# The gated recurrence ahead of the softmax steps, and its blocks first in the output projection

**Profile.** The page is one execution under the profiler, slowest core; times in us unless marked ns, Lnnn a source line. Parts: engine busy times, 40 slices in busy tenths (PEclk is TensorE's granted clock), DMA queues, the critical chain, the costliest instruction groups (busy, mean ns, idle before and its releaser), DMA issues.

```text
span 2393.7 us, 39354 instructions
## 1 busy us (share of the span) xinstructions
PE 2254.1 (94%) x17046; PEld 2022.7 (85%) x17046; DVE 1269.7 (53%) x1954; ACT 1077.3 (45%) x1713; POOL 54.3 (2%) x100
## 2 busy tenths in 40 slices
PE   6999989999999999989996989999999999998998
PEld 5999869998999799879995766888888886567997
DVE  3445566556555666365556326764443663455665
ACT  3444455445444554354445526552332451354544
POOL 0000100000000000000000000000000000000000
PEclk9999999999999999989998999999999999999999
DMA  8454525545554544245545121022223433203451
GB/s 315 177 193 176 224 106 218 198 165 218 188 193 168 209 187 165 106 179 195 190 159 194 71 71 53 1 106 89 88 88 119 155 131 129 100 13 138 186 194 54
DMA packets 51628, 353.60 MB, mean 148 GB/s; under 512 B 8064, under 2 KB 8448, under 8 KB 8832
## 3 DMA queue, kind: packets, MB, share of 16 engines
q1 hardware_dynamic: 47520, 346.05, 38.5%
q10 hardware_dynamic: 864, 4.63, 0.5%
q0 software_dynamic: 3072, 0.40, 0.1%
HBM read 349.61 MB, written 1.05 MB: 146 GB/s over the span
## 4 chain that ended last, share of the span: by engine, by line
PE 86%; DVE 7%; ACT 3%; DMA 1%; issue 1%; SPq 0%; POOL 0%; ACTq 0%; DVEq 0%
PE ps L784 13%; PE ps L785 13%; PE ps L786 13%; PE ps L2490 5%; PE ps L920 5%; PE ps L2491 5%; PE ps L2492 5%; PE ps L390 3%; PE ps L391 2%; PE ps L392 2%; PE ps L2220 2%; PE ps L2221 2%; PE ps L2222 2%; PE ps L1455 1%; PE ps L973 1%; PE ps L986 1%
## 5 line engine op out<-in xcount | busy, mean ns | idle before, releaser
L365 DVE TENSOR_TENSOR wl<-ring,wh 128x1024 fp32r<-128x1024 f32 x406 | 477.6, 1221 | 269.1 <-ACT wh L360 268.9
L784 PE MATMUL ps<-xs,wh 128*128 128x256 f32 x1760 | 503.8, 286 | 27.0 <-DVE wl L365 14.1
L785 PE MATMUL ps<-xs,wl 128*128 128x256 f32 x1760 | 502.1, 285 | 0.0
L786 PE MATMUL ps<-xs,wh 128*128 128x256 f32 x1760 | 501.9, 285 | 0.0
L360 ACT ACTIVATE wh<-ring 128x1024 fp32r<-128x1024 f32 x406 | 405.0, 1049 | 167.0 <-PE ps L786 127.1
L784 PEld LDWEIGHTS ps<-xs,wh 128*128 128x128 f32 x1760 | 342.1, 194 | 31.0 <-issue 21.0
L785 PEld LDWEIGHTS ps<-xs,wl 128*128 128x128 f32 x1760 | 342.3, 194 | 0.0
L786 PEld LDWEIGHTS ps<-xs,wh 128*128 128x128 f32 x1760 | 342.1, 194 | 0.0
L784 PE MATMUL ps<-hh,wh 128*128 128x256 f32 x880 | 249.2, 283 | 0.7 <-DVE hl L886 0.7
L785 PE MATMUL ps<-hh,wl 128*128 128x256 f32 x880 | 249.1, 283 | 0.0
L786 PE MATMUL ps<-hl,wh 128*128 128x256 f32 x880 | 249.1, 283 | 0.0
(11 more groups left out here) (441 smaller groups left out, 4016.7 us busy)
## 6 DMA issues: line engine op xcount, KB each, us to landing
ring<-wstream SPq DMA_DIRECT2D x329, 1024.0 KB, 4.9
ada_rows<-ada_stage POOLq DMA_DIRECT2D x96, 4.0 KB, 4.1
CN<-consts ACTq DMA_DIRECT2D x1, 1136.0 KB, 15.7
X<-xin ACTq DMA_DIRECT2D x1, 1024.0 KB, 10.6
X<-cin ACTq DMA_DIRECT2D x1, 1024.0 KB, 9.2
out<-X SPq DMA_DIRECT2D x1, 1024.0 KB, 3.9
PT__65<-pin ACTq DMA_DIRECT2D x1, 512.0 KB, 18.9
ab_w<-wab ACTq DMA_DIRECT2D x1, 512.0 KB, 3.5
```

The source lines that it names most:

```text
L365: dve.tensor_tensor(lo, tile_of(i), hi.bitcast(F32), ALU.subtract).then_inc(low_part, 1)
L784: pe.matmul(out, wh[:, w, c, :], x_hi, start=start, stop=False, skip_group_check=True)
L785: pe.matmul(out, wl[:, w, c, :], x_hi, start=False, stop=False, skip_group_check=True)
L786: return pe.matmul(out, wh[:, w, c, :], x_lo, start=False, stop=True, skip_group_check=True)
```

**Starting point.**

| what | value |
| --- | --- |
| time, median of 3 (lowest to highest) | 2394.52 us (2393.4 to 2398.42) |
| the profiled execution | 2394.99 us, span 2393.7 us |
| busy over the span: PE, PEld, DVE, ACT | 94%, 85%, 53%, 45% |
| mean granted TensorE clock | 0.975 |
| 296 to 304 us: PE, DVE, ACT busy | 4.31, 4.84, 4.87 of 8 us, clock 0.95 |
| 304 to 312 us: PE, DVE, ACT busy | 7.48, 6.60, 7.94 of 8 us, clock 0.63 |
| 312 to 320 us: PE, DVE, ACT busy | 6.20, 7.36, 4.91 of 8 us, clock 1.00 |
| 320 to 324 us: PE, DVE, ACT busy | 0.00, 3.05, 2.84 of 4 us, clock 0.95 |
| 324 to 328 us: PE, DVE, ACT busy | 3.86, 4.00, 4.00 of 4 us, clock 0.62 |
| 328 to 344 us: PE busy | 16.00 of 16 us, clock 1.00 |

**Task.**

```python
def rg_lru(x, w_a, b_a, w_x, b_x, lam):
    xb = x.reshape(*x.shape[:2], B_BLOCKS, B_BLOCK)
    r = jax.nn.sigmoid(jnp.einsum('bshi,hij->bshj', xb, w_a).reshape(x.shape) + b_a)
    i = jax.nn.sigmoid(jnp.einsum('bshi,hij->bshj', xb, w_x).reshape(x.shape) + b_x)
    log_a = (-RG_C * r * jax.nn.softplus(-lam)).astype(jnp.float32)
    a = jnp.exp(log_a)
    u = jnp.sqrt(-jnp.expm1(2.0 * log_a)) * (i * x).astype(jnp.float32)
    ...
    _, h = lax.associative_scan(combine, (a, u), axis=1)
    return h.astype(x.dtype)

def mixer_ab(x, w_in, sinks, conv_w, conv_b, w_a, b_a, w_x, b_x, lam, w_out):
    proj = x @ w_in
    ...
    ya = sliding_window_sink_attention(q, k, v, sinks)
    bx = causal_dwconv(bx, conv_w) + conv_b
    yb = rg_lru(bx, w_a, b_a, w_x, b_x, lam) * jax.nn.gelu(bg)
    return jnp.concatenate([ya, yb], axis=-1) @ w_out
```

**Patch.** The exponential, hyperbolic tangent and root of the recurrence, its vector passes and its scan are issued before the attention's steps and no longer between them. Four of the mixer's activation blocks and four weight tiles are split earlier, some between softmax steps. The projection takes the blocks in the order 4, 5, 6, 7, 0, 1, 2, 3, with the rows of its weights rolled to match. One probability buffer and one buffer of transposed probabilities move from `xs` to `H`, and the exponential's function table is asked for after the root.

```diff
--- before.py
+++ after.py
@@ -1064,8 +1064,8 @@
         ab_la, ab_a, ab_m1 = (put(n, [4, T], over=("hsc", 4096 * i)) for i, n in enumerate(("ab_la", "ab_a", "ab_m1")))
         ab_nsink = ab_cols[:, 0:8]
         ab_hba, ab_hbx, ab_sp, ab_e1, ab_c4, ab_e2 = (ab_cols[:, 8 + 4 * j:12 + 4 * j] for j in range(6))
-        ab_pb = [put(f"ab_pb{j}", [1024], over=("xs", 4096 * j)) for j in range(3)]
-        ab_pt = [put("ab_pt0", [1024], over=("xs", 12288)), put("ab_pt1", [1024], over=("big", 65536))]
+        ab_pb = [put(f"ab_pb{j}", [1024], over=(b, at)) for j, (b, at) in enumerate((("xs", 0), ("xs", 4096), ("H", 0)))]
+        ab_pt = [put("ab_pt0", [1024], over=("H", 4096)), put("ab_pt1", [1024], over=("big", 65536))]
         ab_out_a, ab_out_v = sem("ab_in_copied_scalar"), sem("ab_in_copied_vector")
         lru_v = Steps(sem("lru_vector"), ["nsink", "c4", "conv", "cubic", "gelu", "la", "neg", "ix", "u", "y"])
         lru_a = Steps(sem("lru_scalar"), ["square", "tanh"] + [("gate", k) for k in range(8)] + ["a", "tanh_la", "root"])
@@ -1129,21 +1129,21 @@
             pe.wait_ge(*lru_a.at(("gate", 7)))
             pe_attention(att_ab)
             pe.wait_ge(o_copied, 4)
-            for c in range(KC):
-                i = TILE0["ab_out"] + c
-                pe.wait_ge(x_low, 4 * XSPLITS.index("ab2") + c // 2 + 1)
+            for n in range(KC):
+                i, c = TILE0["ab_out"] + n, (n + 4) % KC
+                pe.wait_ge(x_low, 4 * XSPLITS.index("ab2") + n // 2 + 1)
                 pe.wait_ge(low_part, i + 1)
                 for o in range(KC):
                     y, w = ps[:, o // 2, (o % 2) * T:(o % 2 + 1) * T], BUF[i]
-                    pe.matmul(y, wh[:, w, o, :], xs[:, c, 0, :], start=(c == 0 and o % 2 == 0), stop=False,
+                    pe.matmul(y, wh[:, w, o, :], xs[:, c, 0, :], start=(n == 0 and o % 2 == 0), stop=False,
                               skip_group_check=True)
                     pe.matmul(y, wl[:, w, o, :], xs[:, c, 0, :], start=False, stop=False, skip_group_check=True)
-                    mm = pe.matmul(y, wh[:, w, o, :], xs[:, c, 1, :], start=False, stop=(c == KC - 1),
+                    mm = pe.matmul(y, wh[:, w, o, :], xs[:, c, 1, :], start=False, stop=(n == KC - 1),
                                    skip_group_check=True)
                 mm.then_inc(proj_done, 1)
 
         def act_mixer_ab():
-            t0 = TILE0["ab_in"]
+            t0, t1 = TILE0["ab_in"], TILE0["ab_out"]
             act_high(t0 + 2)
             act.wait_ge(*x_normed("ffn1_0"))
             act.dma_start(ab_w[:, :, :], wab).then_inc(in_wab, 16)
@@ -1170,35 +1170,39 @@
                         dst, hb = ((ab_tr, ab_hba), (ab_ti, ab_hbx))[k // 4]
                         act.activation(dst[:, k % 4, :], ps[:, 4 + k // 2, (k % 2) * T:(k % 2 + 1) * T], ACT.Tanh,
                                        bias=hb[:, k % 4:k % 4 + 1], scale=0.5).then_inc(*lru_a(("gate", k)))
+                    act.wait_ge(*lru_v.at("la"))
+                    act.activation(ab_a[:, :, :], ab_la[:, :, :], ACT.Exp).then_inc(*lru_a("a"))
+                    act.activation(ab_tr[:, :, :], ab_la[:, :, :], ACT.Tanh).then_inc(*lru_a("tanh_la"))
+                    act_high(t1)
+                    act_high(t1 + 1)
             act.wait_ge(*raw_tile("ab_in", 0))
             act.activation(ab_k[:, :], row(0), ACT.Copy).then_inc(ab_out_a, 1)
+            act.wait_ge(*lru_v.at("neg"))
+            act.activation(ab_la[:, :, :], ab_m1[:, :, :], ACT.Sqrt, scale=-1.0).then_inc(*lru_a("root"))
+            act.preload_act_table_set("natural_log_exp_and_others")
             for tt in range(2):
                 act.wait_ge(*raw_tile("ab_in", 1 + tt))
                 act.activation(ab_v[:, tt, :], ps[:, 1 + tt, 0:P], ACT.Copy).then_inc(ab_out_a, 1)
 
-            def recurrence_a():
-                act.wait_ge(*lru_v.at("la"))
-                act.activation(ab_a[:, :, :], ab_la[:, :, :], ACT.Exp).then_inc(*lru_a("a"))
-                act.activation(ab_tr[:, :, :], ab_la[:, :, :], ACT.Tanh).then_inc(*lru_a("tanh_la"))
-
-            def recurrence_root():
-                act.wait_ge(*lru_v.at("neg"))
-                act.activation(ab_la[:, :, :], ab_m1[:, :, :], ACT.Sqrt, scale=-1.0).then_inc(*lru_a("root"))
-            act_attention(att_ab, [recurrence_a, recurrence_root])
-            t1 = TILE0["ab_out"]
-            act.wait_ge(o_copied, 4)
-            for q in range(4):
-                if q == 2:
-                    act_high(t1 + 4)
-                    act_high(t1 + 5)
-                    act.wait_ge(*lru_v.at("y"))
+            def y_high(q):
                 c = slice(2 * q, 2 * q + 2)
                 act.activation(xs[:, c, 0, :], ab_y[:, c, :], ACT.Copy).then_inc(x_high, 1)
-                if q < 2:
-                    act_high(t1 + 2 * q)
-                    act_high(t1 + 2 * q + 1)
-            for t in (6, 7):
-                act_high(t1 + t)
+
+            def recurrence_high():
+                act.wait_ge(*lru_v.at("y"))
+                y_high(2)
+                y_high(3)
+
+            def weights_high():
+                act_high(t1 + 2)
+                act_high(t1 + 3)
+            idle = lambda: None
+            act_attention(att_ab, [idle, recurrence_high, idle, weights_high])
+            act.wait_ge(o_copied, 4)
+            for q in range(2):
+                y_high(q)
+                act_high(t1 + 4 + 2 * q)
+                act_high(t1 + 5 + 2 * q)
 
         def dve_mixer_ab():
             t0 = TILE0["ab_in"]
@@ -1250,42 +1254,43 @@
             s.then_inc(*lru_v("la"))
             a, tr, ti, la, m1 = (b[:, :, :] for b in (ab_a, ab_tr, ab_ti, ab_la, ab_m1))
 
-            def square_of_a():
-                dve.wait_ge(*lru_a.at("a"))
-                vdone(dve.tensor_tensor(m1, a, a, ALU.mult))
-                dve.wait_ge(*lru_a.at("tanh_la"))
-                dve.scalar_tensor_tensor(m1, m1, 1.0, tr, ALU.add, ALU.mult).then_inc(*lru_v("neg"))
-
-            def gated_input():
-                dve.wait_ge(*lru_a.at(("gate", 7)))
-                dve.scalar_tensor_tensor(ti, ti, 1.0, ab_xb[:, :, :], ALU.add, ALU.mult).then_inc(*lru_v("ix"))
-                dve.wait_ge(*lru_a.at("root"))
-                dve.wait_ge(*lru_v.at("ix"))
-                dve.scalar_tensor_tensor(m1, ti, 0.5, la, ALU.mult, ALU.mult).then_inc(*lru_v("u"))
-
-            def scan_tokens():
-                dve.wait_ge(*lru_v.at("u"))
-                for t in range(4):
-                    s = dve.tensor_tensor_scan(ab_tr[:, t, :], ab_a[:, t, :], ab_m1[:, t, :], 0.0, ALU.mult, ALU.add)
-                vdone(s)
+            dve.wait_ge(*lru_a.at("a"))
+            vdone(dve.tensor_tensor(m1, a, a, ALU.mult))
+            dve.wait_ge(*lru_a.at("tanh_la"))
+            dve.scalar_tensor_tensor(m1, m1, 1.0, tr, ALU.add, ALU.mult).then_inc(*lru_v("neg"))
+            dve.wait_ge(*lru_a.at(("gate", 7)))
+            dve.scalar_tensor_tensor(ti, ti, 1.0, ab_xb[:, :, :], ALU.add, ALU.mult).then_inc(*lru_v("ix"))
+            t1, k = TILE0["ab_out"], 4 * XSPLITS.index("ab2")
+            dve_low(t1)
+            dve_low(t1 + 1)
+            dve.wait_ge(*lru_a.at("root"))
+            dve.wait_ge(*lru_v.at("ix"))
+            dve.scalar_tensor_tensor(m1, ti, 0.5, la, ALU.mult, ALU.mult).then_inc(*lru_v("u"))
+            dve.wait_ge(*lru_v.at("u"))
+            for t in range(4):
+                s = dve.tensor_tensor_scan(ab_tr[:, t, :], ab_a[:, t, :], ab_m1[:, t, :], 0.0, ALU.mult, ALU.add)
+
+            vdone(s)
+
+            def recurrence_out():
                 dve.scalar_tensor_tensor(z, bg, 0.5, tr, ALU.mult, ALU.mult).then_inc(*lru_v("y"))
-            idle = lambda: None
-            dve_attention(att_ab, [square_of_a, idle, gated_input, idle, scan_tokens])
-            dve.wait_ge(*lru_v.at("y"))
-            t1, k = TILE0["ab_out"], 4 * XSPLITS.index("ab2")
-            for q in range(4):
+
+            def y_low(n, q):
                 c = slice(2 * q, 2 * q + 2)
-                dve.wait_ge(x_high, k + q + 1)
+                dve.wait_ge(x_high, k + n + 1)
                 dve.tensor_tensor(xs[:, c, 1, :], ab_y[:, c, :], xs[:, c, 0, :].bitcast(F32),
                                   ALU.subtract).then_inc(x_low, 1)
-                if q < 2:
-                    dve_low(t1 + 2 * q)
-                    dve_low(t1 + 2 * q + 1)
-                if q == 2:
-                    dve_low(t1 + 4)
-                    dve_low(t1 + 5)
-            for t in (6, 7):
-                dve_low(t1 + t)
+
+            def recurrence_low():
+                y_low(0, 2)
+                y_low(1, 3)
+            idle = lambda: None
+            dve_attention(att_ab, [recurrence_out, idle, recurrence_low, idle, lambda: dve_low(t1 + 2),
+                                   lambda: dve_low(t1 + 3)])
+            for q in range(2):
+                y_low(2 + q, q)
+                dve_low(t1 + 4 + 2 * q)
```

(3 more changed lines are left out.)

**Effect.** Run time stayed within half a per cent, down by 0.35%.

The changed kernel takes 2384.62 us (median of 11 runs, 2378.32 to 2387.22), the kernel before in the same comparison 2392.39 us (median of 11, 2388.93 to 2398.42). The ratio is 0.9965 with a 95% interval of 0.9954 to 0.9976: faster by 0.35% (0.24 to 0.46%), which at 2392.39 us is 8.4 us (5.7 to 11.0).

The account below looks back on a forecast made before the run. No engine was taken as full from 291 to 324 us; a chain between TensorE, VectorE and ScalarE bounds it. Side work leaving it starts the projection 6.0 us earlier, little clock counted: 2388.3 us, range 2385.0 to 2392.8.

Parts of the forecast that it names:

- Side work inside the softmax steps is paid in full: Between 291 and 324 us no engine is full; side work inside the chain of four softmax steps costs its whole length.
- the exponential and the two vector passes: Recurrence work after the first step's exponentials, 0.95, 1.23 and 1.22 us, holding up the second step's maximum by 3.4 us.
- the scans and the product: Recurrence work of 2.36 and 1.23 us before the last two copies out of PSUM, partly hidden behind the copies' own wait.
- The first scores start about 1 us later: Ahead of the copies of v, ScalarE gets the root and two table loads, delaying the scores about 1 us.
- The attention's last copy ends near 318.0 us instead of 321.14 us: End of the softmax steps, found by walking them with the listed durations: near 318.0 instead of 321.14 us.
- the two weight parts in the fourth step: Weight splits made in the fourth softmax step hold the next copy of transposed probabilities about 2 us.
- The 3.0 us of splitting between last copy and projection go: From 321.14 to 324.14 us activations and weights are split; after the change the projection starts as soon as copies are through.
- The low clock at the projection's start may give back up to 1.5 us: First 4 us of projection ran at clock 0.62; a shorter gap before may return up to 1.5 us, little of it counted.
- the mis-sized walk: Stepping through the softmax steps with the listed durations, which put the last copy's end near 318.0 instead of 321.14 us.
- The gain is kept to the end: After the projection: its weights are ahead of it and the rest follows its end, so the gain should be kept.
- The strongest way to the other side: Splits between softmax steps delay exponentials or copies and low clock spreads over attention's matmuls: about 6 us more, 2396 us.
- my sum: Walk of the steps to the projection's start: near 318.1 instead of 324.14 us, 6.0 us earlier.

**Why the prediction was wrong in size and right in direction.**

The main cause of the measured outcome is that the recurrence left the chain of softmax steps. Counted from the k tile's first matmul, which neither kernel moves (it opens the input projection's tile for k, ahead of the attention), the whole change had the projection's result ready for its first reader 8.61 us earlier. With the recurrence's move alone (old order of blocks, all splits after the attention) it was ready 6.47 us earlier, and the kernel took 2382.74 us against 2392.85 us (ratio 0.9962, 0.9948 to 0.9976), as fast in timed runs as the whole change (2384.62 us against 2392.39 us, ratio 0.9965, 0.9954 to 0.9976). The rest of the 8.61 us is 1.3 us of TensorE's clock in the projection and 0.84 us of an earlier start.

I forecast 2388.3 us from 2394.52 us, a gain of 6.2 us, with a range down to 2385.0 us. Measured was 2384.62 us, a gain of 8.4 us (5.7 to 11.0) by the ratio and of 7.8 us by the medians. The kernel before also measured 2.1 us lower in the comparison, at 2392.39 us, than the 2394.52 us I counted from; with it the 6.2 us would have meant 2386.2 us. Point by point:

- *Side work inside the softmax steps is paid in full; moved into VectorE's 11.7 us of idleness it costs little.* The second half is right: all of it left the chain that ended last, and VectorE waited only 1.25 us before the first maximum. The first half holds for the exponential and the two vector passes, put at 3.4 us: with the recurrence's move alone the second step's exponentials start 3.41 us earlier, although the first scores start 0.65 us later. It does not hold for the rest. The root and its two table loads, 3.62 us of ScalarE, for which the prediction names nothing as leaving, were worth a further 1.96 us together with the vector passes beside them, and the scans and the product, 3.59 us, only 1.15 us; that a part of these was hidden the prediction did say.
- *The first scores start about 1 us later, for the root and two table loads ahead of the copies of v.* Right: 0.66 us later. On the chain stand a load of 1.28 us, the root of 1.06 us and another load of 1.28 us. The Trainium skill, "ScalarE: Activation LUTs", section "What ACT_TABLE_LOAD costs", gives about 1283 ns for the load, which the trace agrees with, and a drain of about 1380 ns besides, which these rows don't show: the root begins 0.01 us after its load ends, and the copies of v 0.01 us after the second.
- *The attention's last copy ends near 318.0 us instead of 321.14 us, 3.1 us earlier.* This is a term that was mis-sized: counted from the k tile's first matmul it came 4.40 us earlier, 1.3 us more. Two of its parts were too large. The first scores came 0.66 us later and not 1 us. And the two weight parts in the fourth step held the next copy of transposed probabilities for about 1.5 us and not 2: it started at 311.80 us, 2.23 us after its transposes (309.57 us), where with the recurrence ahead and no such parts it started 0.73 us after them (306.82 and 306.09 us). That is some 0.8 us of the 1.3. For the rest there is an argument and no run that isolates it: whole durations were added, while neighbours on one engine overlap a little. In the changed kernel two weight conversions of 1.05 us each run as a pair in 2.01 us, and two vector passes of 1.23 and 1.22 us started 1.14 us apart (285.72 and 286.86 us). The Trainium skill, "ScalarE: Activation LUTs", section "What ACT_TABLE_LOAD costs", says that back-to-back activations overlap by about 93 ns, and the trace agrees (2 x 1.05 - 2.01 = 0.09 us).
- *The 3.0 us of splitting between last copy and projection go.* Right as to the gap: 3.01 us before, 0.06 us after. But as a reason for the gain it is mostly an exchange. With the recurrence ahead and the splits left at the end, the last copy ended 2.12 us earlier than in the whole change, so the splits placed between the softmax steps cost 2.12 of the 2.95 us that they save. About 0.5 us of that is a weight low part of 1.22 us that VectorE began at 315.44 us, just before the last values were done: these ended at 316.02 us and were copied only at 316.57 us. The prediction named both sides of the trade without working out what it was worth by itself: 0.84 us.
- *The low clock at the projection's start may give back up to 1.5 us, but I count little of it.* This is the step that failed, together with the mis-sized walk: a term put near nothing that was worth 1.26 us. The projection's length fell from 24.58 to 23.32 us, 1.26 us. The cause was the idle gap: with four dummy matmuls in the gap of the kernel before, and the start of the projection unmoved (40.46 and 40.50 us), it lasted 23.31 us. With the recurrence ahead alone, which leaves a gap of 3.48 us, it lasted 24.62 us, and with three dummy matmuls in that gap 23.31 us. The rows of the kernel before had shown a clock of 0.62 over the first 4 us and TensorE at 0.00 busy in the 4 us ahead of it, and I had no row that spoke against the whole of the 1.3 us coming back. The Trainium skill, "TensorE: Matmul & The Clock Gate", section "HAM oscillation — how this bites in real kernels", tells of waits for DMA between groups of matmuls that put the clock back to its low level, so that the next group starts cold. These runs show the same behind waits for VectorE and ScalarE, and with that rule the 1.3 us would have belonged in the sum.
- *The gain is kept to the end.* Right: the next stage starts 12.47 us after the result is first read, 12.48 us before.
- *The strongest way to the other side, side work between steps and a low clock spread over the attention, 2396 us.* The side work did cost 2.12 us, which the sum had for the most part. The clock went the other way: 1.00 in every stretch from 296 to 344 us, and TensorE's longest wait inside the attention's steps had become 1.61 us, from 3.41 us; that the one comes of the other here is argued, no run isolates it. It mattered little: with only two weight tiles split ahead and the recurrence still between the steps, the stretch from 304 to 312 us happened to run at 0.99 instead of 0.63, and the fourth step's exponentials started 0.14 us earlier.

Of the 3.7 us between the forecast of 2388.3 us and the measured 2384.62 us, 2.1 us are thus the lower time of the kernel before, which is no merit or fault of the forecast, and 1.6 us are the gain. The two misses, 1.3 us in the walk and 1.3 us of clock, are the 2.6 us between the 6.0 us of my sum and the 8.61 us of the trace, and both have the same sign.

**What to carry to other kernels.**

Side work laid between the steps of a pipeline in which three engines wait for each other can lengthen it even on an engine that is half idle; a hole in front of the pipeline is the place for it, here 6.5 of 8.6 us. How much a piece costs depends on where it sits and not on its length: 3.4 us ahead of the second step's maximum were paid in full, 3.6 us of scans and product cost 1.15 us. Work moved from behind such a pipeline into it is an exchange and not a saving: price what it delays inside (2.1 us) against what it saves behind (3.0 us). And when an edit closes an idle gap ahead of a long run of matmuls, count the low clock that the rows show behind that gap as part of the gain, 1.3 us here.

**What the runs showed of the hardware.**

Dummy matmuls whose result is overwritten keep TensorE's clock at its upper level (2.4 GHz, shown as 1.00) through a wait on other engines, at no cost in latency when they end before the wait does: four of them in a gap of 4.6 us, or three in one of 3.5 us, shortened the following 192 matmuls from 24.6 to 23.3 us. Put in too many, ten of 0.88 us each in the same 4.6 us, they delayed the projection by 3.48 us (43.94 us against 40.46).

Where the low clock falls differs between executions. Before the change it was at 304 to 312 us (0.63) and at 324 to 328 us (0.62); with two weight tiles split ahead, and nothing else of TensorE's work changed up to then, it was at 312 to 320 us (0.59), and the projection ran at 1.00; with ten dummy matmuls behind an unchanged attention the stretch from 304 to 312 us stood at 0.79. A single trace shows one such pattern and not the mean over the runs.

The transposes of the attention follow the clock too: in the kernel before one of 128 by 128 in fp32 lasts 272 to 273 ns at a granted clock of 1.00 and 477 ns in the stretch at 0.63.
